# Decode rows of the expert results: one table and one multiplication in the last pair, in place of one multiplication per pair

### Which function is being tuned?

```
def hier_moe(u, w_rg, b_rg, w_re, b_re, w1, w3, w2):
    x = u.reshape(-1, D_MODEL)                     # 264 tokens x 1024
    ...
    combine = jnp.einsum('tk,tke->te', wts, jax.nn.one_hot(eid, MOE_EXPERTS, dtype=F32))
    h = jax.nn.silu(jnp.einsum('td,edf->tef', x, w1)) * jnp.einsum('td,edf->tef', x, w3)
    y = jnp.einsum('tef,efd->td', h * combine[:, :, None].astype(h.dtype), w2)
    return y.reshape(shp)
```

### What does the change do?

`to_first` is the one-hot matrix that places the 8 decode tokens in the first 8 slots of each of the 16 experts. It is multiplied by their weights and turned once, in the first pair, into `dec_back`. In each pair but the last ScalarE copies the results' first 72 rows (twice 512 columns) into `yg_dec`, and its queue then issues two transfers, each of 8 rows of 4 KB, from there into the table `dec_rows`, which lies in the buffer `uT`. In the last pair four matmuls multiply the whole table by `dec_back`, VectorE copies the product, and two more matmuls turn it. The last pair's own decode rows go back as before.

```diff
@@ -1297,7 +1297,7 @@
         to_row = sb("to_row", [128, 2, TT, 2, CAP])
         to_first = sb("to_first", [128, NE, NB])
         room = sb("room", [128, 6280])
-        facing, dec_to, dec_sum = sb("facing", [128, 2, 2, CAP]), sb("dec_to", [128, PAIRS, 32]), sb("dec_sum", [128, D // 4])
+        facing, dec_back, dec_sum = sb("facing", [128, 2, 2, CAP]), sb("dec_back", [128, 32]), sb("dec_sum", [128, D // 4])
 
         def one(c):
@@ -1353,8 +1353,9 @@
         hT = in_room(2696, [128, EF, PAIR])
         yg = in_room(4232, [PAIR, D])
         x_dec = u_nat[:, 0].rearrange("p k (e r) -> p k e r", e=NE)
-        turns, back_dec, slot_weight = in_room(0, [PAIR, 2, 128]), in_room(256, [PAIR, 32]), in_room(288, [PAIR, 2])
-        yg_dec, yg_far = in_room(1672, [PAIR, D]), in_room(3208, [PAIR, D])
+        turns, slot_weight = in_room(0, [PAIR, 2, 128]), in_room(288, [PAIR, 2])
+        yg_dec, yg_far = in_room(5256, [CAP + NB, D]), in_room(3208, [PAIR, D])
+        dec_rows = uT[:].rearrange("p k t -> p (k t)")[:, 0:D]
 
         def back_to(t):
             return turns[:, t - 1]
...
@@ -1554,9 +1557,7 @@
                     link(TTn(weight[:], comb[:, :, first], comb[:, :, second], ALU.add))
                     link(nc.vector.tensor_scalar(jump[:], jump[:], -1.0, None, ALU.add))
                     link(nc.vector.scalar_tensor_tensor(out=bound[:], in0=weight[:, 1:TT], scalar=LEAST, in1=jump[:], op0=ALU.max, op1=ALU.add))
-                    link(nc.vector.memset(dec_to[:], 0.0))
-                    link(TTn(dec_to[:, :, 0:NB], ident[:, 128 - NB:128].rearrange("p (o b) -> p o b", o=1).to_broadcast([128, PAIRS, NB]),
-                             weight[:, 0].rearrange("p (a o) -> p a o", o=1).to_broadcast([128, PAIRS, NB]), ALU.mult))
+                    link(TTn(to_first[:], to_first[:], comb[:, 0].rearrange("p (e o) -> p e o", o=1).to_broadcast([128, NE, NB]), ALU.mult))
 
                 def first_places():
 
@@ -1624,8 +1625,12 @@
 
                     if not last:
                         fill(p)
+                        if p == 0:
+                            dve.wait_ge(*gate_filled.at(1))
+                            nc.vector.memset(dec_rows, 0.0).then_inc(*dec_cleared.one())
                         dve.wait_ge(*weights_turned.of(p, 1, 1))
-                        nc.vector.tensor_copy(back_dec, bank[SPARE][:, 256:288]).then_inc(*from_row_ready.one())
+                        if p == 0:
+                            nc.vector.tensor_copy(dec_back[:], bank[SPARE][:, 352:384])
                         facing_slots = bank[SPARE][:, 0:256].rearrange("p (t i) -> p t i", t=2)
                         nc.vector.tensor_scalar(turns[:], facing_slots, 0.0, None, ALU.not_equal).then_inc(*from_row_ready.one())
                         nc.vector.tensor_reduce(slot_weight[:], facing_slots, AX.X, ALU.max).then_inc(*from_row_ready.one())
...
@@ -1635,21 +1640,17 @@
                             dve.wait_ge(*back_filled.at(4 * p + i + 1))
                             nc.vector.tensor_tensor(xT[:, 2 * i:2 * i + 2, 0:LP], xT[:, 2 * i:2 * i + 2, 0:LP], bank[b][:].rearrange("p (c t) -> p c t", c=2),
                                                     ALU.add).then_inc(*x_added.one())
-                        dve.wait_ge(*dec_made.at(p + 1))
-                        made = bank[Y[0]][:, 0:D // 4]
-                        if p == 0:
-                            nc.vector.tensor_copy(dec_sum[:], made).then_inc(*dec_added.one())
-                        else:
-                            dve.wait_ge(*dec_added.at(p))
-                            nc.vector.tensor_tensor(dec_sum[:], dec_sum[:], made, ALU.add).then_inc(*dec_added.one())
+                    else:
+                        dve.wait_ge(*dec_made.at(1))
+                        nc.vector.tensor_copy(dec_sum[:], bank[Y[0]][:, 0:D // 4]).then_inc(*dec_added.one())
 
                 def add_last():
-                    dve.wait_ge(*dec_made.at(PAIRS))
+                    dve.wait_ge(*dec_made.at(2))
                     last_tokens = xT[:, :, LP:T].rearrange("p (g h) b -> p h g b", h=2)
                     for h in range(2):
                         ins = nc.vector.tensor_tensor(last_tokens[:, h], last_tokens[:, h], bank[X[0]][:, 32 * h:32 * h + 32].rearrange("p (g b) -> p g b", g=4), ALU.add)
                     ins.then_inc(*dec_added.one())
-                    dve.wait_ge(*dec_added.at(PAIRS))
+                    dve.wait_ge(*dec_added.at(2))
                     for c in range(KT):
                         dve.wait_ge(*back_filled.at(4 * (PAIRS - 1) + c + 1))
                         nc.vector.tensor_tensor(xT[:, c], xT[:, c], bank[(GATE, UP, HT, SPARE)[c % 4]][:, 0:T], ALU.add).then_inc(*x_added.one())
...
@@ -1794,23 +1795,17 @@
                         for t in range(TT):
                             mm = nc.tensor.transpose(bank[SPARE][:, tok0[t]:tok0[t] + 128], w_row[:, t].rearrange("p e r -> p (e r)"), ident)
                     else:
-                        if p == 0:
-                            pe.wait_ge(*comb_done.at(6 + 16 + 4))
                         pe.wait_ge(*to_row_ready.at(4 * p + 2))
                         for t in range(2):
-                            nc.tensor.transpose(bank[SPARE][:, 128 * t:128 * t + 128], facing[:, t].rearrange("p e r -> p (e r)"), ident)
-                        mm = nc.tensor.matmul(bank[SPARE][:, 256:288], to_row[:, p % 2, 0].rearrange("p e r -> p (e r)"), dec_to[:, p], start=True, stop=True)
+                            mm = nc.tensor.transpose(bank[SPARE][:, 128 * t:128 * t + 128], facing[:, t].rearrange("p e r -> p (e r)"), ident)
+                        if p == 0:
+                            pe.wait_ge(*comb_done.at(6 + 18 + 1))
+                            mm = nc.tensor.transpose(bank[SPARE][:, 256:384], to_first[:].rearrange("p e r -> p (e r)"), ident)
                     mm.then_inc(*weights_turned.one())
-                    if last:
-                        pe.wait_ge(*dec_added.at(PAIRS - 1))
-                        for h in range(2):
-                            mm = nc.tensor.matmul(bank[X[0]][:, 32 * h:32 * h + 32], dec_sum[:, 128 * h:128 * h + 128],
-                                                  ident.rearrange("p (g r) -> p g r", g=4)[:, :, 0:NB], start=True, stop=True)
-                        mm.then_inc(*dec_made.one())
-                    else:
+                    if not last:
                         pe.wait_ge(*to_row_ready.at(4 * p + 3))
                         if p:
-                            pe.wait_ge(*dec_added.at(p))
+                            pe.wait_ge(*dec_copied.at(2 * p))
                         gather(p + 1, 0)
 
                     pe.wait_ge(*hg_ready.of(p, 1, 1))
@@ -1820,6 +1815,17 @@
                     mm.then_inc(*turned.one())
                     if not last:
                         gather(p + 1, 1)
+                    else:
+                        pe.wait_ge(*dec_in.at(2 * (PAIRS - 1)))
+                        for g in range(4):
+                            mm = nc.tensor.matmul(bank[Y[0]][32 * g:32 * g + 32, 0:D // 4], dec_back[:], dec_rows[:, D // 4 * g:D // 4 * g + D // 4],
+                                                  start=True, stop=True)
+                        mm.then_inc(*dec_made.one())
+                        pe.wait_ge(*dec_added.at(1))
+                        for h in range(2):
+                            mm = nc.tensor.matmul(bank[X[0]][:, 32 * h:32 * h + 32], dec_sum[:, 128 * h:128 * h + 128],
+                                                  ident.rearrange("p (g r) -> p g r", g=4)[:, :, 32 - NB:32], start=True, stop=True)
+                        mm.then_inc(*dec_made.one())
                     pe.wait_ge(*hT_ready.of(p, 1, 1))
 
 
...
@@ -1846,10 +1852,10 @@
                         mm.then_inc(*down_filled.one())
 
                     if not last:
-                        pe.wait_ge(*from_row_ready.at(3 * p + 2))
+                        pe.wait_ge(*from_row_ready.at(2 * p + 1))
                         for half in range(2):
                             for k, (t, rows) in enumerate(((1, yg), (2, yg_far))):
-                                pe.wait_ge(*yg_ready.at(6 * p + 3 * half + k + 1))
+                                pe.wait_ge(*yg_ready.at(4 * p + 2 * half + k + 1))
                                 for i in (2 * half, 2 * half + 1):
                                     pe.wait_ge(*x_added.at(4 * p + i + 1))
                                     for c in (2 * i, 2 * i + 1):
@@ -1857,17 +1863,12 @@
                                         mm = nc.tensor.transpose(bank[(GATE, UP, HT, SPARE)[i]][:, o:o + 128], rows[:, 128 * c:128 * c + 128], back_to(t))
                                     if k:
                                         mm.then_inc(*back_filled.one())
-                        pe.wait_ge(*yg_ready.at(6 * p + 6))
-                        for g in range(4):
```

(30 more changed lines are left out.)

### Where does the old version spend its time?

The page is one execution under the profiler, slowest core; times in us unless marked ns, Lnnn a source line. Parts: engine busy times, 40 slices in busy tenths (PEclk is TensorE's granted clock), DMA queues, the critical chain, the costliest instruction groups (busy, mean ns, idle before and its releaser), DMA issues. The chain is left out here.

```text
span 1970.9 us, 28426 instructions
## 1 busy us (share of the span) xinstructions
PE 1898.9 (96%) x11011; PEld 1187.7 (60%) x11011; DVE 842.2 (43%) x2016; ACT 632.7 (32%) x1480; POOL 120.6 (6%) x100
## 2 busy tenths in 40 slices
PE   9999999999999887899999999999999999999998
PEld 7877764444778555654445887644437877764343
DVE  4699243332112338343332363333314699242332
ACT  3489121112112216321112334211113489221111
POOL 0233000000100000000000000000000233000000
PEclk9999999999999868999999999999999999999999
DMA  9888959999837887679999468599997788959998
GB/s 331 254 300 256 366 214 421 420 420 399 276 112 247 288 257 291 235 282 420 422 421 358 148 214 335 219 421 420 421 412 243 241 301 256 363 201 421 421 421 329
DMA packets 243169, 629.67 MB, mean 319 GB/s; under 512 B 14185, under 2 KB 169113, under 8 KB 193353
## 3 DMA queue, kind: packets, MB, share of 16 engines
q1 hardware_dynamic: 231176, 613.88, 82.9%
q0 software_dynamic: 2368, 8.48, 1.4%
q10 hardware_dynamic: 9472, 5.28, 0.9%
HBM read 600.39 MB, written 35.56 MB: 323 GB/s over the span
## 5 line engine op out<-in xcount | busy, mean ns | idle before, releaser
L760 PE MATMUL bank<-uT,ring 128*128 128x264 f32 x1280 | 300.8, 394 | 3.6 <-DVE s_xbc L1095 3.5
L760 PEld LDWEIGHTS bank<-uT,ring 128*128 128x128 f32 x1280 | 244.7, 194 | 53.0 <-issue 7.6
L1785 PE MATMUL bank<-late,e_room 128*64 128x512 f32 x1216 | 267.1, 594 | 0.1
L1785 PEld LDWEIGHTS bank<-late,e_room 128*64 128x64 f32 x1216 | 85.8, 137 | 170.7 <-issue 167.8
L1623 DVE TENSOR_TENSOR e_room<-e_room,bank 128x512 f32<-128x512 f32 x32 | 22.0, 687 | 366.4 <-PE bank L1785 366.4
L1785 PE MATMUL bank<-ring,e_room 128*64 128x512 f32 x768 | 169.3, 593 | 0.0
L1829 PE MATMUL bank<-late,e_room 128*64 128x512 f32 x640 | 143.5, 596 | 5.8 <-DMA late<-in_moe_w 3.0
L1958 ACT ACTIVATE e_room<-bank 128x512 f32<-128x512 f32 x32 | 19.1, 597 | 319.3 <-PE bank L1785 319.3
L857 PE MATMUL bank<-s_xbc,ring 128*128 128x264 f32 x512 | 116.4, 388 | 3.8 <-ACT s_xbc L1002 3.8
L1785 PEld LDWEIGHTS bank<-ring,e_room 128*64 128x64 f32 x768 | 54.5, 137 | 108.3 <-issue 108.3
L1636 DVE TENSOR_TENSOR xT<-xT,bank 128x512 f32<-128x512 f32 x112 | 69.4, 682 | 112.9 <-PE bank L1857 112.9
(11 more groups left out here) (552 smaller groups left out, 2544.0 us busy)
## 6 DMA issues: line engine op xcount, KB each, us to landing
late<-in_moe_w SPq DMA_DIRECT2D x232, 1024.0 KB, 18.3
ring<-in_moe_w SPq DMA_DIRECT2D x144, 1024.0 KB, 15.1
ring<-in_m_w_in SPq DMA_DIRECT2D x40, 1024.0 KB, 8.7
late<-in_ssm SPq DMA_DIRECT2D x32, 512.0 KB, 6.8
out_ssm_s<-late SPq DMA_DIRECT2D x32, 512.0 KB, 4.1
ring<-in_m_w_out SPq DMA_DIRECT2D x16, 1024.0 KB, 9.0
late<-in_cache_cmp SPq DMA_DIRECT2D x64, 256.0 KB, 4.6
ring<-in_h_w_in SPq DMA_DIRECT2D x16, 1024.0 KB, 6.5
```

The lines of the kernel that those rows point to most:

```text
L760: mm = nc.tensor.matmul(bank[p % 3][:, 0:T], W.view(s, KT, 256)[:, k, c:c + 128], uT[:, k], start=(k == 0), stop=(k == KT - 1))
L1785: mm = nc.tensor.matmul(bank[b][CAP * j:CAP * j + CAP, :], xg[:, EK // 2 * h + k, CAP * j:CAP * j + CAP], rows_of(p, key)[:, k], start=(h ...
```

### How long did it take before?

| | before |
| --- | --- |
| median of 3 runs | 1971.21 us (1970.57 to 1974.18) |
| span of the profiled execution | 1970.9 us |
| its TensorE matmul busy time | 1898.9 us (96%) |
| its VectorE, ScalarE busy time | 842.2 us (43%), 632.7 us (32%) |
| moved by its transfers | 629.67 MB |
| TensorE idle before L1829 until a weight transfer landed, whole span | 3.0 us, 4 times, longest 1.4 us |
| TensorE idle before L1829 until ScalarE's copy at L1963 | 2.7 us, 4 times |

### What was expected?

The prediction took the weight stream as the bound, slightly behind TensorE: 0 us gained from TensorE's savings, 0 us for the moved multiplications and 3 us net added by the transfers gave 1974.2 us, range 1966 to 1981.

### What happened to the run time?

The kernel now needs 1.4% more time.

| | before | after |
| --- | --- | --- |
| median | 1970.89 us (1963.19 to 1974.18, 4 runs) | 1998.05 us (1991.52 to 2005.47, 4 runs) |
| ratio to before | | 1.0137, 95% interval 1.0109 to 1.0164 |
| span of the profiled execution | 1970.9 us | 1994.2 us |
| the four expert layers, from the first w1 matmul to the start of the last 16 multiplications back | 209.1, 208.6, 208.9, 209.8 us | 216.0, 216.8, 216.4, 216.9 us |
| their sum | 836.3 us | 866.1 us |

The kernel became 27 us slower, and the loss lies in the expert layers: 29.8 us more in the two profiled executions, where the rest of the program took no longer (1134.6 us before, 1128.1 after). Each layer lost about the same, 7 to 8 us.

The account below looks back on a forecast made before the run.

Parts of the forecast that it names:

- The weight stream ends last, not TensorE: In each expert layer the last pair's final 16 matmuls wait 1.41 us for weights; TensorE's 20 us saving counts 0.
- The rival way to a faster kernel: Freed buffers pace the weight stream, so TensorE's 20 us count: about 1954 us; chance of faster by over 0.2%: 0.19.
- The multiplications moved to the last pair fall into its wait for weights and count 0: In each layer's last pair, four added multiplications with a copy behind them fall into the wait for weights: 0 us.
- 64 KB a pair at the stream's 2.66 us per MB is 4.9 us, and 3 us net: Two added transfers in each of 28 pairs, 1.8 MB, share full DMA engines: 4.9 us by bytes, 3 us likeliest net.
- Small transfers may cost more each, or may partly fit into gaps: Caveat on the 4.9 us for the added transfers, in both directions; 3 us taken as the likeliest net cost.

### Why was the prediction wrong: the bound was right, the price of the transfers was not?

The prediction was 1974.2 us with a range of 1966 to 1981; the changed kernel took 1998.05 us (ratio 1.0137, interval 1.0109 to 1.0164). The main cause of the loss: 56 small transfers between two places in SBUF, each of 8 rows of 4 KB that land in 8 neighbouring partitions, hold up the weight transfers for which the last matmuls of every expert layer wait. Added alone to the kernel before, they make it 1.0158 times as long; left out of the changed kernel, its time is that of before (0.9998).

**"The weight stream ends last, not TensorE": right.** TensorE was 96% busy, but some of the last matmuls of a layer waited for their weights, and the transfers ran at 421 GB/s through nearly the whole layer. The rival way to a faster kernel, that TensorE's time counts after all and gives 20 us, didn't come about: with the small transfers left out, all the work that TensorE was spared gave nothing (1970.33 against 1969.85 us, expert layers 836.8 against 836.3), and its wait for weights grew from 3.0 to 14.6 us.

**"The multiplications moved to the last pair fall into its wait for weights and count 0": nearly right.** With the small transfers left out, the last w2 matmuls no longer waited for weights, and the last multiplications back began 4.6 us after the layer's last weight packet, against 4.2 to 4.3 before. So they cost about 0.4 us a layer, 1.6 us in all, and as the weights then landed a little sooner, the four layers together took only 0.5 us longer (836.8 against 836.3).

**"64 KB a pair at the stream's 2.66 us per MB is 4.9 us, and 3 us net": this step failed.** The expert layers lost 29.8 us. The 4.9 us are a fair price for the packets' own time: 448 packets of 176 ns over 16 engines are 4.9 us. (That the two agree is in part luck: 2.66 us per MB is the mean over all that the queue carries, and the weights at 421 GB/s take 2.38, which would make 4.4 us.) What was missing, and put at nothing, is what they do to other packets. Some 66 weight packets of 8 KB near each pair's two transfers took 330 ns to over 680 in place of 314. That is 11.6 us of engine time a pair, which over 16 engines and 28 pairs is 20.3 us. Together it makes 25 us. The expert layers lost 27.6 us where the transfers were added alone and 29.8 us in the changed kernel. In the latter about 2 us of the loss lie behind the weights: the last multiplications back begin 4.7 to 4.9 us after a layer's last weight packet, against 4.2 to 4.3 before. The price of a MB came from the queue whose 1 MB transfers of weights land in all 128 partitions, and it was used for transfers that land in 8.

**"Small transfers may cost more each, or may partly fit into gaps": the first right in direction and wrong in kind, the second wrong.** It is no cost per transfer. With the rows cut to 512 B, as many transfers and packets cost 2.5 us in the expert layers. Nothing of the full rows fitted into gaps: the prediction took 3 us of its 4.9 as the likeliest, and more than all of it came. With the same bytes landing four partitions apart the loss was 14.2 us (850.5 against 836.3), and with them taken four partitions apart but landing side by side it stayed at 29.8 us. So about half of the loss comes from where the rows land, and nothing measurable from where they are taken. The other half stayed with rows four partitions apart.

Why neighbouring rows cost more than spread ones is, beyond that, a reading that no run here shows. By the Trainium skill, "SBUF — State Buffer", section "Door 1: The DMA port swizzle", four neighbouring partitions share one of 16 ports for transfers, so 8 side by side reach two ports and 8 that lie four apart reach eight. The trace agrees in that spreading the landing rows cut the delay of weight packets from 11.6 to 3.1 us a pair. By the same section a port carries 27.2 GB/s; an estimate from that is 16 KB in 0.6 us for each of two ports. Were 8 engines held for that long, which is an assumption, it would be 4.8 us of engine time. The packets near the first transfer of a pair were delayed by 4.6 us in sum, so that one size fits; the second transfer's 7.0 us it doesn't give. By the Trainium skill, "DMA: Bandwidth & Descriptors", section "The descriptor swizzle", in a transfer to all 128 partitions each engine writes one port, engines 0 to 7 those of the lower 64 partitions and the others those of the upper. The second transfer lands in the upper half, and if it too uses the first eight engines, it meets the weights of the other eight; that would fit both its larger delay and the 2.5 us that stay when its rows are spread, but no run here shows which engine carries what. That stays open, and so do the 2 to 4 us that are still missing between these sums and what was measured.

### What carries over to other kernels?

When transfers already fill the DMA engines, a page that shows TensorE 96% busy hides the true bound: look at the last wait of the stage, and count TensorE's savings as nothing if it is for a landing. Don't price a small transfer by its bytes at the stream's rate. Ask where it lands, and measure what it does to the packets around it: here 64 KB a pair cost 1.0 us with the rows side by side and 0.5 us with them four partitions apart, where their own packets take 0.18 us. Whether landing in more than 8 partitions would cost less still was not tried. Keeping the decode rows on TensorE, at the cost of five small matmuls a pair, was the cheaper way here (1971 against 1998 us).

### What did the runs show of the hardware that was not expected?

- A transfer of 32 KB from SBUF to SBUF, in 8 packets of 4 KB, delayed some 30 to 36 other packets of 8 KB by 4.6 to 7.0 us in sum, while its own packets took 166 and 186 ns in the mean (the first and the second of a pair), against 163 and 166 ns with the landing rows spread. The weight packets were the slow ones, though it was the small packets' place that made the difference.
- A full stream doesn't look disturbed in the busy share: the DMA share read 1.02 at 342 GB/s and 1.01 at 418. Only GB/s shows it.
- TensorE's granted clock fell to the lower of its two levels, 1.2 GHz, for 3.4 us around the end of each of the seven waits for weights of over 2.3 us in the changed kernel's expert layers, and 32 matmuls took 8.79 us in place of 7.09. It didn't fall behind every such wait: with the source rows spread, four of eight waits of 2.4 to 2.5 us went without. It cost little: from the start of a layer's last 32 w1 and w3 matmuls to its last multiplications back it took 19.12 us with the fall (1968.05 to 1987.17), and 18.96 us in the kernel without small transfers (1940.32 to 1959.28), which had no fall there but a wait of 1.32 us between these matmuls. The first row is of the changed kernel's wait, the second of the fall behind it:

```profile
1934.00:1937.00 3.00, 0.77 (x4) 0.00 (x0) 0.00 (x0) 0.00 (x0) 0.00 (x0) 1.00 1.02 423
1938.40:1941.60 3.20, 3.20 (x10) 1.22 (x8) 0.00 (x0) 0.00 (x0) 0.00 (x0) 0.50 1.00 412
```
